# Transformer block with expert retrieval: the first tile's half rows of V in two stages, 32 blocks of V ahead, the second tile's branch sums and gate products one slot later

## The chip, the cores and the metric

The kernel runs on one core of one Trainium2 chip. The metric is the device time of one execution in microseconds; lower is better. The engines are TensorE (PE in the rows, PEld for its weight loads), VectorE (DVE), ScalarE (ACT), GpSimd (POOL) and SyncE (SP). SyncE and GpSimd issue the DMAs that matter here: SyncE those with fixed addresses, GpSimd the gathers, in which each of the 128 partitions fetches a row of its own.

## What is computed

A block on 256 tokens of width 2048 in float32: a sparse attention with three branches beside a latent attention, merged by gates and projected, and then a feed-forward layer in which every token picks its own experts. The last part is the one that matters here:

```python
def peer_ffn(h, w_q, sub_keys, u, v):
...
    qry = (h @ w_q).reshape(B, T, PEER_HEADS, 2, half)
    s = jnp.einsum('bthpd,hpnd->bthpn', qry, sub_keys).astype(jnp.float32)
    s1, i1 = lax.top_k(s[:, :, :, 0], PEER_TOPK)
    s2, i2 = lax.top_k(s[:, :, :, 1], PEER_TOPK)
...
    top_s, pos = lax.top_k(cand_s, PEER_TOPK)
    expert = jnp.take_along_axis(cand_i, pos, axis=-1)
    gate = jax.nn.softmax(top_s, axis=-1).astype(dt)
...
        act = jax.nn.gelu(jnp.einsum('cd,ced->ce', hs, u[es]))
        return jnp.einsum('ce,ced->cd', gs * act, v[es])
```

There are 8 heads and 16 picks each, so 128 picks of a token among 16384 experts. Each expert has a row of 2048 numbers in the table `u` and one in `v`. A token needs 128 dot products with rows of `u`, and a sum of 128 rows of `v` with the resulting coefficients.

## The kernel before

The tokens are two tiles of 128 (a token is a partition). The first tile goes ahead of the second: while its experts are fetched and multiplied on VectorE, TensorE does the attention and the projections of the second.

**Rows of U.** Pick k of a tile is one gather of 128 rows of 2048 numbers (1 MB) by GpSimd into a ring of `RING` places, and one VectorE operation (`dot`, line 2309), which leaves one number per token. The function `u_row` issues the gathers. There are 128 per tile, 256 in all.

**Rows of V, far half.** The sum over V is made in two ways. Columns 1024 to 2047 (the far half) are gathered: a half row is a gather of 128 x 1024 numbers (0.5 MB). Of the first tile, 64 half rows are fetched by `v0_row` of GpSimd between the rows of U of the second tile. ScalarE makes a diagonal matrix with the coefficients of the pick (`v0_diag`), and TensorE multiplies and adds up in PSUM banks 2 and 3 (`v0_row`, line 1716). The other 64 of the first tile, and the 128 of the second, are fetched after the last row of U (`v_row`), and VectorE adds them up (`v_added`, line 2354).

**Rows of V, near half.** Columns 0 to 1023 are done without a gather: the whole table is read in 128 blocks of 128 experts (512 KB), and TensorE multiplies each by a matrix that holds the coefficient of each token and expert (`A_T`, 128 x 128 x 128 numbers per tile; `block_products`, line 1725). Before this `A_T` must be made: VectorE makes so-called hot rows (`hots`, lines 2332 to 2337) from turned coefficients and indices (`turn_stats`), ScalarE scales part of them (`hot_times`), TensorE multiplies them for four tokens at a time (`a_rows`, line 1708) and ScalarE copies the result (`a_kept`). The list `BLOCKS` says which block serves which tile: the first `NB` = 24 blocks are loaded once for the first tile alone, while the second tile's `A_T` is made, and once more at the end for the second tile alone; the other 104 serve both at once. That is 152 loads.

**Order.** Each engine has its order written out by hand. VectorE, TensorE and ScalarE go through 128 slots (`SLOTS`), one for each dot of the first tile. In slots 5 to 60 they also do the attention of the second tile, in 61 to 92 the branch and output projections (two weight tiles per slot, `mix_slot`), in 93 to 99 the norm, in 100 to 116 the queries. Then come the 128 dots of the second tile in 32 groups of four; VectorE also makes one set of hot rows of the first tile per group, and TensorE does two half rows. Then hot rows of the second tile with the 24 blocks that serve one tile, and then the other blocks.

**Waits.** `u_free` counts dots done, `v_free` half rows added, `d_used` blocks used. GpSimd fetches into a place of a ring when the count shows it free. SyncE issues the blocks in order, each when its place (`Vblk`, six of them) is free. From dot 16 the dots read their second operand, `h2`, from PSUM, where ScalarE has copied it (`h2_across`).

In `second_projections` of VectorE, `merge(1, n)` adds one quarter of the branch products of the second tile and `y_gated` multiplies its output by the gates. Each waits for TensorE to finish the weight tiles of its slot.

## Time and profile before

| | us |
|---|---|
| median of three runs | 2204.44 |
| lowest and highest | 2204.02, 2207.51 |
| the profiled execution, whole time | 2207.1 |
| its span in the trace | 2205.3 |
| TensorE busy in the span | 1738.8 (79%) |
| VectorE busy | 1488.6 (67%) |
| mean DMA rate | 348 GB/s |

Shares of the whole span are a mean over stages with different limits, so the span is read by stage: which engine is busy without a pause, and at what rate DMA runs. A wait is charged to what released it last. TensorE has two clock levels, 1.2 and 2.4 GHz; the granted clock in the rows is the mean over a stretch as a part of the upper one.

### The profile page before, as it was taken

What the parts mean: (1) busy time and instruction counts of PE and PEld (TensorE: products, weight loads), DVE (VectorE), ACT (ScalarE), POOL (GpSimd) and SP (SyncE); (2) the same over time, 40 slices, a digit from 0 to 9 for tenths busy, and PEclk for the clock granted to TensorE, in tenths of its full rate; (3) what the DMA queues carried; (4) which work ended last, traced back from release to release, by engine and by line L of the source; (5) the groups of instructions that cost most, each with busy time, mean ns of one, the idle gap of its engine ahead of it and who ended that gap; (6) DMA issues with size and microseconds to landing.
All of it is one profiled execution on the core that took longest, in us unless ns stands there. A gap on an engine that the chain in (4) does not pass through costs nothing.

```text
span 2205.3 us, 15638 instructions
## 1 busy us (share of the span) xinstructions
PE 1738.8 (79%) x4869; PEld 851.7 (39%) x4869; DVE 1488.6 (67%) x2505; ACT 429.2 (19%) x993; POOL 603.3 (27%) x692
## 2 busy tenths in 40 slices
PE   5999999999999676676746714544556999999997
PEld 3444454444445344422212312222223554444442
DVE  5788556715114799955557499999998776555554
ACT  3111121123202333510111022222222630000000
POOL 4322121100000422211122134444443234434441
PEclk9999999999999655589888956777778999999999
DMA  9999969955987877899987979999998899999998
GB/s 343 367 381 397 369 241 370 381 189 212 363 308 273 360 278 267 300 369 385 357 348 317 378 286 401 398 402 400 401 401 357 306 352 398 392 385 388 390 397 326
DMA packets 183662, 768.08 MB, mean 348 GB/s; under 512 B 19584, under 2 KB 26080, under 8 KB 141468
## 3 DMA queue, kind: packets, MB, share of 16 engines
q0 software_dynamic: 92160, 503.36, 58.1%
q1 hardware_dynamic: 89524, 262.87, 32.8%
q10 hardware_dynamic: 1896, 0.86, 0.1%
q8 instruction: 39, 0.64, 0.1%
q14 instruction: 43, 0.35, 0.0%
HBM read 764.89 MB, written 2.13 MB: 348 GB/s over the span
## 4 chain that ended last, share of the span: by engine, by line
PE 51%; DVE 26%; DMA 19%; issue 3%; ACT 1%; POOL 1%; DVEq 0%; SPq 0%; ACTq 0%
PE PS L1725 19%; DVE arena L2309 16%; PE PS L1161 14%; PE PS L1617 9%; DMA arena<-in_ada_w_dram 5%; DMA arena<-in_peer_w_q_dram 4%; DMA arena<-in_w_out_dram 3%; DMA arena<-in_w_branch_nsa_dram 2%; DMA arena<-in_w_branch_mla_dram 1%; DMA arena<-in_peer_v_dram 1%; PE PS L1708 1%; DMA arena<-in_peer_u_dram,arena 1%; PE PS L1585 1%; DVE arena L1816 1%; PE PS L1223 1%
## 5 line engine op out<-in xcount | busy, mean ns | idle before, releaser
L2309 DVE CUSTOM_DVE_ANT_0 arena<-arena,PS 128x2048 f32<-128x2048 f32 x240 | 538.4, 2280 | 3.7 <-DVE topi L2180 2.9
L651 POOL DMA_INDIRECT arena<-in_peer_u_dram,arena x256 | 253.4, 990 | 839.5 <-DVE dots L2309 592.3
L1725 PE MATMUL PS<-arena 128*128 128x512 f32 x1024 | 447.7, 595 | 5.9 <-DMA arena<-in_peer_v_dram 5.8
L1617 PE MATMUL PS<-arena 128*128 128x512 f32 x688 | 326.1, 621 | 89.0 <-DMA arena<-in_peer_w_q_dram 35.8
L1161 PE MATMUL PS<-arena 128*128 128x512 f32 x720 | 320.8, 596 | 1.4 <-ACT arena L751 1.4
L1725 PEld LDWEIGHTS PS<-arena 128*128 128x128 f32 x1024 | 192.5, 191 | 243.4 <-issue 229.2
L1708 PE MATMUL PS<-arena 128*128 128x128 f32 x512 | 93.3, 343 | 216.2 <-ACT arena L1094 216.2
L2354 DVE SCALAR_TENSOR_TENSOR PS<-arena,mod_rows_sb,PS 128x1024 f32<-128x1024 f32 x127 | 163.6, 1288 | 126.4 <-DMA arena<-in_peer_v_dram,mod_rows_sb 126.3
L1617 PEld LDWEIGHTS PS<-arena 128*128 128x128 f32 x688 | 128.1, 195 | 277.2 <-issue 144.1
L1161 PEld LDWEIGHTS PS<-arena 128*128 128x128 f32 x720 | 133.9, 191 | 150.4 <-issue 145.9
L1708 PEld LDWEIGHTS PS<-arena 128*128 128x128 f32 x512 | 83.3, 245 | 254.0 <-ACT arena L1094 242.6
L651 POOL DMA_INDIRECT arena<-in_peer_v_dram,mod_rows_sb x128 | 121.0, 945 | 170.7 <-DVE PS L2354 166.8
L651 POOL DMA_INDIRECT arena<-in_peer_v_dram,causal x128 | 124.2, 970 | 154.0 <-DVE PS L2354 107.6
L1861 DVE SCALAR_TENSOR_TENSOR arena<-arena,csil 128x2048 f32<-128x2048 f32 x60 | 141.0, 2350 | 18.9 <-DMA arena<-in_ada_w_dram 17.7
L1716 PE MATMUL PS<-arena 128*128 128x512 f32 x256 | 148.7, 736 | 0.0
L1223 PE MATMUL PS<-arena 128*128 128x512 f32 (+1 forms) x320 | 134.0, 576 | 5.1 <-DVE arena L1796 5.1
L569 POOL DMA_DIRECT2D arena<-in_ada_w_dram x64 | 33.9, 530 | 291.5 <-DVE arena L1861 209.1
L2354 DVE SCALAR_TENSOR_TENSOR PS<-arena,cstat,PS 128x1024 f32<-128x1024 f32 x64 | 82.3, 1286 | 40.8 <-DMA arena<-in_peer_v_dram,causal 40.5
L1816 DVE SCALAR_TENSOR_TENSOR arena<-arena,csil 128x512 f32<-128x512 f32 x120 | 90.1, 751 | 21.4 <-DMA arena<-in_ada_w_dram 16.9
L1223 PEld LDWEIGHTS PS<-arena 128*128 128x128 f32 x320 | 60.8, 194 | 72.2 <-issue 66.4
L1716 PEld LDWEIGHTS PS<-arena 128*128 128x128 f32 x256 | 61.5, 253 | 68.0 <-issue 68.0
L1100 ACT COPY arena<-PS 128x512 f32<-128x512 f32 x64 | 66.9, 1045 | 69.3 <-PE PS L1708 69.3
(300 smaller groups left out, 1565.2 us busy)
## 6 DMA issues: line engine op xcount, KB each, us to landing
arena<-in_peer_v_dram SPq DMA_DIRECT2D x152, 512.0 KB, 6.7
arena<-in_ada_w_dram POOLq DMA_DIRECT2D x64, 1024.0 KB, 7.9
arena<-in_w_in_dram SPq DMA_DIRECT2D x112, 512.0 KB, 8.1
arena<-in_ada_w_dram POOLq DMA_DIRECT2D x64, 512.0 KB, 12.6
arena<-in_w_out_dram SPq DMA_DIRECT2D x64, 512.0 KB, 6.2
arena<-in_peer_w_q_dram SPq DMA_DIRECT2D x64, 512.0 KB, 8.0
arena<-in_w_branch_nsa_dram SPq DMA_DIRECT2D x32, 512.0 KB, 8.3
arena<-in_w_branch_mla_dram SPq DMA_DIRECT2D x32, 512.0 KB, 7.5
```

The source lines that it names most:

```text
L651: pool.indirect_dma_start(dst, None, tab, bass.IndirectOffsetOnAxis(ap=idx, axis=0)).then_inc(landed, 16)
L1100: nc.scalar.copy(A_T[t].rearrange("p i t -> p t i")[:, m4:m4 + 4, :], PS[:, 4 * t + m % 2, :].rearrange("p (t i) -> p t i", t=4)).then_inc ...
L1161: ins = nc.tensor.matmul(PS[:, bank + t, 0:cols], lhs[:, kk, t * P:(t + 1) * P], wring[:, m % WSLOTS, k, 0:cols], start=(kk == 0), stop=(k ...
L1223: ins = nc.tensor.matmul(PS[:, bank + t, 0:cols], hT[:, kk, t * P:(t + 1) * P], wring[:, m % WSLOTS, i, 0:cols], start=(kk == k1), stop=(k ...
L1617: ins = nc.tensor.matmul(PS[:, 4 + a % 2 * 2 + b, :], lhs[:, k, :], tile[:, b * NC:(b + 1) * NC], start=first, stop=last)
L1708: ins = nc.tensor.matmul(PS[:, 4 * t + m % 2, k * P:(k + 1) * P], hot2[t][m % 2][:, k, :], hot1[m % 2][:, k, :], start=True, stop=True)
L1716: ins = nc.tensor.matmul(PS[:, 2 + k, :], diag[n % 4], Vrow0[n % V0RING][:, k * NC:(k + 1) * NC], start=(n == 0), stop=(n == V0_ROWS - 1), ...
L1725: ins = nc.tensor.matmul(PS[:, 4 * t + k, :], A_T[t][:, j, :], Vblk[n % DRING][:, k * NC:(k + 1) * NC], start=(j == NB * t), stop=(j == (N ...
L1816: ins = v.scalar_tensor_tensor(out=part, in0=w, scalar=csil[:, j:j + 1], in1=part, op0=ALU.mult, op1=ALU.add)
L1861: ins = v.scalar_tensor_tensor(out=acc, in0=w, scalar=csil[:, j:j + 1], in1=acc, op0=ALU.mult, op1=ALU.add)
L2309: v.tensor_tensor_reduce(row, row, h, 1.0, 0.0, ALU.mult, ALU.add, dots[:, e:e + 1]).then_inc(u_free, 1)
L2354: ins = v.scalar_tensor_tensor(out=sums_t, in0=Vrow[n % VRING], scalar=coef_v[t][:, k:k + 1], in1=sums_t, op0=ALU.mult, op1=ALU.add)
```

## The change

The far half of V changes its place for the first tile. `V_B` = 64 half rows are now fetched, turned into diagonals and multiplied in slots 14 to 124 of the first tile's dots (`v_slot`: two in three slots up to slot 60, then one in two), into a ring of five places. The other 64 are done during the second tile's dots (`v_step`): `V_C` = 48 at three per group of four dots, in a ring of six, and then 16 at one per group, in two places. VectorE adds only the second tile's 128.

The near half: `NB` = `EARLY` + `BESIDE` = 32 + 24, so 56 blocks are loaded twice and 72 once (184 loads). The first 32 are multiplied during the second tile's dots, in the second half of its groups (two per group), and have four places and semaphores of their own. For this VectorE makes the first tile's hot rows twice as fast: two sets per group in groups 0 to 15, none in 16 to 31.

The places come from the ring of U, now `RING` = 7. `h2` stays in SBUF, and the two copies into PSUM go. The doubled index of the half rows is made by one more VectorE operation in `experts`. `merge(1, n)` and `y_gated` of VectorE come one slot later.

```diff
-RING = 8
+RING = 7
...
+        def v_slot(n):
+            return 14 + 3 * n // 2 if n < 32 else 62 + 2 * (n - 32)
+
+        def v_step(n):
+            return (n - V_B) // 3 + 3 if n < V_B + V_C else 19 + n - V_B - V_C
+
+        def v_issue(n):
+            if n < V_B:
+                return v_slot(n) + 1
+            k = n - V_B
+            return ROWS + RING + 4 + (4 * k // 3 if k < V_C else 64 + 4 * (k - V_C))
+        EARLY, BESIDE = 32, 24
+        NB = EARLY + BESIDE
...
-            sp.wait_ge(u_free, 2 * ROWS - 24)
             for n, (j, tiles) in enumerate(BLOCKS):
-                if n < 2:
-                    sp.wait_ge(v_free, V0_ROWS)
-                elif n < DRING:
+                if n < 4:
+                    sp.wait_ge(v_free, V_B + V_C - 4 + n + 1)
+                elif n < EARLY:
+                    sp.wait_ge(d_used, n - 3)
+                elif n < EARLY + 2:
+                    sp.wait_ge(v_free, ROWS)
+                elif n < EARLY + DRING:
                     sp.wait_ge(u_free, 2 * ROWS)
...
             for i in range(2 * ROWS):
                 u_row(i)
-                if i >= ROWS + RING + 4 and i % 2 == 0:
-                    v0_row((i - ROWS - RING - 4) // 2)
...
+                while n < ROWS and v_issue(n) <= i:
+                    v_row(n)
+                    n += 1
...
+                for n in range(V_B):
+                    if v_slot(n) == s + 1:
+                        v_diag(n)
...
-                    if s == mix_slot(8 * n + 7):
+                    if s == mix_slot(8 * n + 7) + 1:
                         merge(1, n)
-                    if s == mix_slot(47 + 16 * (n // 2)):
+                    if s == mix_slot(47 + 16 * (n // 2)) + 1:
                         y_gated(1, n)
...
-                    hots(nb - 4 * PH)
+                    if nb < 4 * PH + 16:
+                        hots(2 * (nb - 4 * PH))
+                        hots(2 * (nb - 4 * PH) + 1)
```

TensorE, near the end of the second tile's attention. L1367 (L1401 in the changed kernel) is a score, L1378 (L1412) turns the probabilities, L1407 and L1416 (L1441 and L1450) weigh the values. Before:

```order
L1367 MATMUL PS<-arena 128x256 x2
L1378 MATMUL PS<-ident,arena 128x128 x4
L1407 MATMUL PS<-arena 64x128 x4
L1378 MATMUL PS<-ident,arena 128x128 x4
L1416 MATMUL PS<-arena 64x128 x4
```

And after; L1708 is here the product of a half row:

```order
L1401 MATMUL PS<-arena 128x256 x2
L1412 MATMUL PS<-ident,arena 128x128 x4
L1708 MATMUL PS<-arena 128x512 x2
L1441 MATMUL PS<-arena 64x128 x4
L1708 MATMUL PS<-arena 128x512 x2
L1412 MATMUL PS<-ident,arena 128x128 x4
L1450 MATMUL PS<-arena 64x128 x4
```

Two half rows stand between the steps that hand over to ScalarE and VectorE.

TensorE, the end of the second tile's dots and the start of its own hot rows. Before, L1708 is `a_rows`, L1716 a half row, L1699 turns the statistics, and L1725 is a block's product:

```order
L1708 MATMUL PS<-arena 128x128 x4
L1716 MATMUL PS<-arena 128x512 x12
L1699 MATMUL PS<-ident,arena 128x128 x3
L1708 MATMUL PS<-arena 128x128 x8
L1725 MATMUL PS<-arena 128x512 x2
```

After, L1708 is a half row, L1762 a block's product, L1744 turns the statistics and L1753 is `a_rows`:

```order
L1708 MATMUL PS<-arena 128x512 x2
L1762 MATMUL PS<-arena 128x512 x4
L1708 MATMUL PS<-arena 128x512 x6
L1762 MATMUL PS<-arena 128x512 x12
L1744 MATMUL PS<-ident,arena 128x128 x3
L1753 MATMUL PS<-arena 128x128 x8
L1762 MATMUL PS<-arena 128x512 x2
```

Where half rows alternated with `a_rows`, one half row now alternates with two blocks, and ahead of the statistics three half rows and six blocks stand in place of the six half rows.

VectorE, between two groups of four dots in the first half of the second tile. Before, one set of hot rows (L2332 to L2337) behind the coefficients (L2225) and ahead of a dot (L2309):

```order
L2225 TENSOR_TENSOR arena<-act_g,gate 128x4
L2332 TENSOR_TENSOR arena<-causal,mod_rows_sb 128x512
L2335 TENSOR_SCALAR arena<-causal,mod_rows_sb 128x128 x2
L2337 TENSOR_TENSOR arena<-causal,mod_rows_sb 128x256
L2309 ISA arena,dots<-arena,PS 128x2048
```

After, with L2376 to L2381 the hot rows and L2353 the dot:

```order
L2274 TENSOR_TENSOR arena<-act_g,gate 128x4
L2376 TENSOR_TENSOR arena<-causal,mod_rows_sb 128x512
L2379 TENSOR_SCALAR arena<-causal,mod_rows_sb 128x128 x2
L2381 TENSOR_TENSOR arena<-causal,mod_rows_sb 128x256
L2376 TENSOR_TENSOR arena<-causal,mod_rows_sb 128x512
L2379 TENSOR_SCALAR arena<-causal,mod_rows_sb 128x128 x2
L2381 TENSOR_TENSOR arena<-causal,mod_rows_sb 128x256
L2353 ISA arena,dots<-arena 128x2048
```

A second set came in here, and the sets behind group 15 went.

## Rows read from the trace of the kernel before

**Rows 1.** The page's chain that ended last, by line.
```profile
PE PS L1725 19%; DVE arena L2309 16%; PE PS L1161 14%; PE PS L1617 9%; DMA arena<-in_ada_w_dram 5%; DMA arena<-in_peer_w_q_dram 4%; DMA arena<-in_w_out_dram 3%; DMA arena<-in_w_branch_nsa_dram 2%; DMA arena<-in_w_branch_mla_dram 1%; DMA arena<-in_peer_v_dram 1%; PE PS L1708 1%; DMA arena<-in_peer_u_dram,arena 1%; PE PS L1585 1%; DVE arena L1816 1%; PE PS L1223 1%
```

**Rows 2.** Windows: length; busy PE, PEld, DVE, ACT, POOL; clock; DMA share; GB/s.
```profile
790.00:946.00 156.00, 100.29 (x355) 64.53 (x354) 148.92 (x342) 67.49 (x171) 40.18 (x42) 0.51 0.79 279
946.00:1131.00 185.00, 132.75 (x272) 49.92 (x272) 98.41 (x160) 13.39 (x28) 31.18 (x33) 0.93 0.97 380
...
1170.00:1288.00 118.00, 69.44 (x176) 28.68 (x174) 76.05 (x110) 17.99 (x33) 26.46 (x28) 0.93 0.90 354
1293.00:1504.00 211.00, 88.52 (x227) 48.88 (x227) 201.69 (x354) 49.60 (x110) 90.56 (x94) 0.71 0.95 385
1504.00:1698.00 194.00, 100.85 (x256) 53.75 (x256) 188.15 (x297) 48.10 (x109) 86.30 (x90) 0.77 0.99 403
...
1790.00:2160.00 370.00, 370.00 (x864) 163.77 (x862) 213.19 (x166) 4.93 (x11) 157.31 (x167) 1.00 1.01 392
```

**Rows 3.** Windows of 10 us; the last column is DMA's rate.
```profile
1060.00:1070.00 10.00, 4.94 (x7) 1.68 (x6) 9.13 (x16) 0.00 (x0) 1.89 (x2) 0.67 1.01 419
...
1650.00:1660.00 10.00, 6.91 (x18) 3.20 (x18) 10.00 (x14) 2.95 (x7) 5.32 (x7) 0.83 1.02 423
...
1810.00:1820.00 10.00, 10.00 (x24) 4.37 (x23) 5.86 (x6) 0.00 (x0) 4.73 (x5) 1.00 1.03 411
```

**Rows 4.** GpSimd's gathers of U rows from 1293 to 1504 us.
```profile
L651 POOL DMA_INDIRECT arena<-in_peer_u_dram,arena x64: 939/944/1407, 1295.7 to 1498.7; - x64
...
DMA to landing us min/median/max: 5.5/9.6/14.0
```

**Rows 5.** TensorE from 1784 us to its end: start, length, line, count.
```profile
1789.56 370.96 PE L1725 MATMUL PS<-arena 128*128 128x512 f32 x864
2161.78 1.98 PE L1725 MATMUL PS<-arena 128*128 128x512 f32 x4 [1.26 <-DMA arena<-in_peer_v_dram]
...
2179.70 17.80 PE L1725 MATMUL PS<-arena 128*128 128x512 f32 x40 [0.58 <-DMA arena<-in_peer_v_dram]
```

**Rows 6.** VectorE's groups from 1790 to 2184 us: half rows of both tiles.
```profile
L2354 DVE SCALAR_TENSOR_TENSOR PS<-arena,mod_rows_sb,PS 128x1024 f32<-128x1024 f32 x127 | 163.6, 1288 | 126.4 <-DMA arena<-in_peer_v_dram,mod_rows_sb 126.3
L2354 DVE SCALAR_TENSOR_TENSOR PS<-arena,cstat,PS 128x1024 f32<-128x1024 f32 x47 | 60.6, 1289 | 40.7 <-DMA arena<-in_peer_v_dram,causal 40.5
```

**Rows 7.** VectorE: hot rows, dots, its wait until 1699 us, the first 16 dots.
```profile
1466.55 0.68 DVE L2332 TENSOR_TENSOR arena<-causal,mod_rows_sb 128x512 f32<-128x512 f32 x1
...
1467.99 2.28 DVE L2309 CUSTOM_DVE_ANT_0 arena<-arena,PS 128x2048 f32<-128x2048 f32 x1
...
1504.22 2.28 DVE L2309 CUSTOM_DVE_ANT_0 arena<-arena,PS 128x2048 f32<-128x2048 f32 x1
...
DVE arena L2309 <- DMA arena<-in_peer_u_dram,arena: 0.6, 1, 0.6
...
L2309 DVE CUSTOM_DVE_ANT_0 arena<-arena x16: 2282/2291/2293, 713.0 to 776.2; 128x2048 f32<-128x2048 f32 x16
```

**Rows 8.** The seam after the last dot, and all half-row products on TensorE.
```profile
1701.53 12.00 PE L1716 MATMUL PS<-arena 128*128 128x512 f32 x24
...
1714.41 0.69 DVE L2332 TENSOR_TENSOR arena<-causal,mod_rows_sb 128x512 f32<-128x512 f32 x1 [14.34 <-ACT mod_rows_sb L1087]
...
L1716 PE MATMUL PS<-arena x256: 592/592/1062, 1334.5 to 1712.9; 128*128 128x512 f32 x128
```

**Rows 9.** Waits of TensorE, then of VectorE, from 790 to 946 us.
```profile
PE PS L1378 <- DVE arena L2043: 28.6, 12, 4.7
...
DVE arena L2309 <- DVE topi L2180: 0.9, 5, 0.2
```

**Rows 10.** TensorE's weight tiles in the branch products; VectorE before the norm.
```profile
1023.30 1.98 PE L1617 MATMUL PS<-arena 128*128 128x512 f32 x4 [2.84 <-DMA arena<-in_w_branch_mla_dram]
1027.07 1.98 PE L1617 MATMUL PS<-arena 128*128 128x512 f32 x4 [1.78 <-DMA arena<-in_w_branch_mla_dram]
...
1136.35 1.47 DVE L2104 TENSOR_TENSOR arena<-PS,arena 128x512 f32<-128x512 f32 x2 [22.80 <-ACT arena L931]
```

More of the change, by code:

```diff
@@ L1691, in _ @@
                         turn_h2(g)
+                for n in range(V_B):
+                    if v_slot(n) == s:
+                        v_row(n)
             def turn_stats(t):
```

206 lines of the change are left out of this document (111 added, 95 removed).

## The prediction

> **What bounds the kernel now.** I read the page's chain first [rows 1]: the chain is TensorE on lines 1725, 1161 and 1617, VectorE on line 2309, and DMA. The share of an engine says little here, so I cut the span by stage [rows 2]. The stages the change touches, in that order of rows, are: attention of the second tile beside the first tile's dots (790 to 946 us), its branch and output products (946 to 1131), its queries (1170 to 1288), the second tile's dots (1293 to 1698, in two rows), the hot rows of the second tile (1698 to 1790), and the blocks of V (1790 to 2198).
> What the reader should see in each: attention is VectorE's (148.9 of 156 us busy), with DMA at only 279 GB/s. The branch and output products are DMA's (380 GB/s, share 0.97), and so are the queries in part. The second tile's dots are VectorE's (201.7 of 211, 188.2 of 194) but with DMA at 385 and 403 GB/s. The blocks are TensorE's (370 of 370) and DMA's (392) at once. What can DMA carry? In 10 us windows it reaches 419 to 423 GB/s where U rows are in it and 411 in the blocks' stage [rows 3]; I take 420 for the first kind. So the dots of the second tile have 4 to 8% of DMA left, the attention a third.
>
> **What moves.** A half row of V is 128 x 1024 floats, a block as much, each 0.524 MB; a U row is 128 x 2048, 1.049 MB [rows 6, 7]. The 128 half rows of the first tile went 64 beside the second tile's dots (through TensorE) and 64 after (through VectorE, among the blocks). Now 64 go beside the first tile's dots, 64 beside the second's, all through TensorE. Blocks whose product serves one tile only rise from 24 to 56 per tile, so 32 more blocks are loaded (+16.8 MB); the 32 extra first-tile products run in the second half of the second tile's dots. Every stage pays or gains; the end of each is what counts.
>
> **Blocks, 1790 us to the end: -62 us.** TensorE runs without a pause from 1789.56: 864 records, four to a tile-product, so 216 in 370.7 us (its tail of 0.27 off), 1.716 us each; then come 7 from 2161.78 to 2179.70, 2.56 us apart, each waiting for its block, and 10 close together [rows 5]. 216 + 7 + 10 is the 232 of the code and one before. After, these are 72 x 2 + 56 = 200: 32 fewer, 32 x 1.716 = 54.9 us. The waits: 2160.25 to 2179.70 is 19.45 us for 7 products of 1.716, so 7.4 us lost, because half rows are still coming until 2181. 175 half rows in 392.6 us is one per 2.24 us [rows 6]. Only 112 are left to do there now: 251 us, as long as the 72 double blocks (247 us). The single blocks after that need 0.524 MB per 1.716 us, 305 GB/s, and have DMA alone. So the waits go too: 62 us. What is late next is TensorE itself. Bounds: -55 (the waits stay) to -65.
>
> **The second tile's dots, first half: +23 us.** VectorE makes one set of hot rows per four dots; now two sets in each of the first 16 groups, none in the last 16. One set takes 1467.99 - 1466.55 = 1.44 us [rows 7], and VectorE has waited for nothing here (0.6 us of DMA until the very end), so 16 x 1.44 = 23.0 us. DMA must carry four U rows and three half rows per group, 5.77 MB; a group lasts 211.1/16 + 1.44 = 14.6 us, so 395 GB/s, which it does. TensorE: 24 records of half rows took 12.00 us, 2.0 us a row [rows 8], so 6 us a group more or less where it is idle for half the stage. ScalarE's scalings are no more than before, and it is 24% busy.
>
> **Second half: +14 us.** Here VectorE alone would take 193.8 - 23 = 171 us. DMA cannot follow. U rows still to be issued at dot 64 are 128 - 64 - 7 = 57, by the ring of seven: 59.8 MB. Half rows issued before the last U row: 17, 8.9 MB. Blocks: 28 of the 32 by then, 14.7 MB. In flight at its start: 9.6 us to landing [rows 4] at 395 GB/s, 3.8 MB. Together 87.1 MB, at 420 GB/s 207.5 us, against 1504.22 to 1698 = 193.8. The gain of having no hot rows is lost to DMA, and 14 us beyond it. The waits for blocks on TensorE hold up only half rows here; GpSimd's U rows queue behind a half row that waits for its place, and VectorE's dots behind those. Bounds: 424 GB/s gives +12, the 403 of the stage's own row +22. At 385, the first half's row, +32.
> The Trainium skill, "DMA: Bandwidth & Descriptors", Specifications, puts HBM for one core at about 358 GB/s. By that figure this half would take 243 us, an estimate, and the whole sum would be +28. The windows at 419 to 423 [rows 3] speak against it.
> The seam: before, six half rows ran for 12.0 us after the last dot, and VectorE waited 14.34 us for the turned statistics [rows 8]. After, two half rows and six blocks stand there, 8 x 1.716 = 13.7 us (the third half row goes earlier) plus a short wait for the last two blocks. I take 0, bounds -2 and +5.
>
> **The first tile's stages: +18 us.** (a) Attention, 32 half rows in slots 14 to 60 of 128. DMA: 16.8 MB on 279 GB/s x 156 us = 43.5 MB makes 387 GB/s, below 420: hidden. TensorE: 32 x 2.0 = 64 us at the upper clock level on 100 busy; it stands idle 28.6 us before turns alone, waiting for VectorE [rows 9], and VectorE's only waits there are for its own results. But the clock stands at 0.51 there [rows 2], and half-row matmuls were seen from 592 ns up to 1062 ns [rows 8]. New waits: behind TensorE's wait for a half row stand the next turn and score, for which ScalarE and VectorE wait; behind GpSimd's wait for a free place stand U rows, with seven slots (some 20 us) to spare. A half row is issued six slots ahead of its product, against 9.6 us to landing. I take +5, bounds 0 and +30 (see the rivals). (b) Branch and output products: 16 half rows, 8.4 MB, 20 us at 420. DMA's slack there is (420 - 380) x 185 us = 7.4 MB, but it lies where both rings are full. Where it is saturated a weight tile comes every 3.77 us [rows 10], which is a tile and a U row; one U row less in the ring saves 2.5 us. I take +8, bounds 0 and +20. (c) The branch sums and gate products one slot later: a dot that VectorE did after its wait it now does in it. Before the norm VectorE waited 22.80 us for ScalarE [rows 10] and only then did the next dot, 2.2 us: -2; elsewhere TensorE doesn't wait for these sums, 0. (d) Queries: 8 or 9 half rows, 4.5 MB, 10.7 us; slack (420 - 354) x 118 = 7.8 MB, mostly late: +5, bounds 0 and +11. (e) An added index operation per head group, the dots' second operand read from SBUF (2291 ns for the first 16, 2.28 us later [rows 7]; some 0.01 us, 240 times, part of it in DMA's time): +2. The two ScalarE copies of h2 that go were waited for by nobody: 0.
>
> **The sum.** 18 + 23 + 14 + 0 - 62 = -7 us. Against the profiled execution's own 2207.1 us that is 2200; the median of the runs, 2204.4, lies 2.7 us lower, so 2198 (rounded).
>
> **The rivals.** (1) The gaps are filled: the half rows go where DMA has less than 420 GB/s to do, and the later sums even out the rings. For it: the shares of 0.97 and 0.90 [rows 2] are not 1. Then (a), (b) and (d) cost 0, (c) and (e) cancel, and the second half costs 12: 23 + 12 - 62 = -27, which is 2177. Against: while tiles come every 3.77 us [rows 10] nothing is free.
> (2) TensorE becomes the bound of the attention. At the lower level a half row takes twice its 2.0 us, 32 x 4.0 = 128 us, with 100 already busy in 156: 72 over, if the clock never rose. It would rise at times, as beside the dots of the second tile (0.71 and 0.77 with TensorE busy 42 and 52% [rows 2]), so I price it at +25 instead of +5: 2217. It decides from the point where VectorE's first wait for a score appears.
> The Trainium skill, "TensorE: Matmul & The Clock Gate", Part 4, says that transposes don't count as activity for the clock. The attention's TensorE work is in good part transposes, and the 0.51 at 64% busy agrees; half rows are plain matmuls and would then lift it, so by that rule the attention would cost nearer +5 than +25.
> (3) DMA gives less when two queues share it: in the second half 403 instead of 420, and (b) at its bound of 20 and (d) at 9. That adds 8 + 12 + 4 = 24 to the sum, +17: 2221. For it: the blocks' stage, two queues of 4 KB rows, reaches 411 in its window and 392 on average [rows 2, 3]. Against: 1060 to 1070 us, U rows and weights, ran at 419 [rows 3].
> (4) The second half runs at the 354 GB/s of the queries' row [rows 2]: 87.1/354 = 246 us, +52 instead of +14, sum +31: 2235. Against: the stage's own 403, and its window at 423. The Trainium skill's figure for HBM, above, would come out near this.
> That the change doesn't do what it says I exclude: the orders show the half rows and blocks where it says.
>
> **How the numbers follow.** Forecast (2190 to 2208) 0.43, rival 1 0.23, rival 2 0.13, rival 3 0.18, rival 4 0.02, something between forecast and the slow rivals, around 2206, 0.01. A measurement here can tell about 0.2% from no change, 4.4 us: the line for faster is 2200.0, for slower 2208.8. The forecast case lies 0.24 below 2200 and 0.19 within; rival 1 is faster. So faster 0.47, same 0.20, slower 0.33. Range for 8 in 10: 2176 to 2222; it leaves out rival 4 and the far halves of the others' spreads.
>
> **What would show it.** Right: TensorE's last run starts about 55 us later than now (1790 + 18 + 37) and has 200 products without waits; half rows end near the last double block; dot 64 of the second tile comes 41 us later (18 + 23); from there VectorE waits for U rows and DMA stands at 415 to 420 in every window. Wrong: VectorE waits for scores in the attention; waits for blocks remain at the end; the second half has DMA below 405 while VectorE waits; the branch and output products take over 200 us instead of 185.

## The result, and the profile after

The changed kernel takes 2222.5 us (median of 3 runs, 2220.1 to 2227.1) against 2204.4 before: ratio 1.0089 with a 95% interval of 1.0056 to 1.0122. It is slower, by about 0.9%, where I had forecast 2198. The profiled execution took 2220.14 us, 13.0 more than that of before (2207.1), so 13 us is what the two traces have to explain.

The windows of the profile of the changed kernel by stage: length; busy PE, PEld, DVE, ACT, POOL; clock; DMA share; GB/s. They answer, one by one, to the six of [rows 2].

```profile
791.00:952.00 161.00, 121.56 (x475) 64.04 (x474) 152.86 (x354) 76.50 (x200) 127.85 (x66) 0.89 0.91 342
952.00:1157.00 205.00, 153.28 (x338) 58.70 (x337) 101.22 (x164) 18.06 (x44) 84.42 (x56) 0.99 1.00 403
1196.00:1314.00 118.00, 86.83 (x223) 36.55 (x221) 74.09 (x108) 17.76 (x41) 60.23 (x38) 1.00 0.99 393
1320.00:1553.00 233.00, 124.09 (x400) 77.84 (x400) 224.08 (x415) 83.50 (x171) 176.90 (x107) 0.76 0.95 374
1553.00:1769.00 216.00, 123.79 (x208) 50.90 (x208) 170.52 (x237) 21.70 (x53) 140.94 (x78) 0.75 1.02 417
1865.00:2210.00 345.00, 345.00 (x809) 152.93 (x807) 149.28 (x118) 6.67 (x17) 101.95 (x108) 1.00 0.96 362
```

The DMA engines now stand at 1.00 in the branch stage and at 1.02 in the second half of the second tile's dots, where VectorE is busy only 171 of 216 us. The waits of that half say for what (us in total, times, longest):

```profile
PE PS L1708 <- DMA arena<-in_peer_v_dram,ones: 88.0, 16, 8.1
DVE arena L2353 <- DMA arena<-in_peer_u_dram,arena: 40.0, 41, 3.6
```

Before, VectorE's wait for U rows was 0.6 us until 1699 us [rows 7]. The blocks' stage became what was forecast, one run of TensorE without a wait (compare [rows 5]):

```profile
1865.35 345.21 PE L1762 MATMUL PS<-arena 128*128 128x512 f32 x804
```

The starts of single dots (numbered 0 to 127 for the first tile, 128 to 255 for the second) cut the 13 us into parts. "Gate" is the last gate product of the second tile on VectorE.

| | before | changed | later by | this part |
|---|---|---|---|---|
| dot 0 | 713.0 | 713.9 | 0.9 | 0.9 |
| dot 60, attention over | 944.0 | 949.8 | 5.8 | +4.9 |
| gate | 1136.3 | 1162.5 | 26.1 | +20.3 |
| dot 96 | 1147.1 | 1171.0 | 23.9 | -2.2 |
| dot 128 | 1293.1 | 1319.7 | 26.6 | +2.7 |
| dot 192 | 1504.2 | 1553.5 | 49.3 | +22.7 |
| last dot over | 1698.1 | 1769.1 | 71.0 | +21.7 |
| second tile's hot rows start | 1714.4 | 1792.3 | 77.9 | +7 |
| TensorE's run of blocks starts | 1789.56 | 1865.35 | 75.8 | -2.1 |
| last block over | 2197.5 | 2210.6 | 13.1 | -62.7 |

### The profile page after: what moved, and what is told of

Read it like the earlier page. It is cut to its first block, busy times and chain, and to the rows that moved or that the text cites. A ratio compares the mean times of both kernels' runs of the same rounds, so it can differ in the third digit from the quotient of the medians.

```text
span 2218.3 us, 16306 instructions
## 1 busy us (share of the span) xinstructions
PE 1808.2 (82%) x5125; PEld 872.0 (39%) x5125; DVE 1414.8 (64%) x2447; ACT 449.1 (20%) x1055; POOL 880.8 (40%) x692
## 4 chain that ended last, share of the span: by engine, by line
PE 49%; DMA 24%; DVE 19%; POOL 4%; issue 3%; ACT 1%; SPq 0%; DVEq 0%; POOLq 0%; ACTq 0%
PE PS L1762 18%; PE PS L1195 14%; DVE arena L2353 10%; PE PS L1651 7%; DMA arena<-in_peer_u_dram,arena 6%; DMA arena<-in_peer_w_q_dram 4%; DMA arena<-in_ada_w_dram 4%; DMA arena<-in_w_out_dram 4%; POOL arena L690 4%; DMA arena<-in_w_branch_nsa_dram 2%; DMA arena<-in_w_branch_mla_dram 2%; PE PS L1257 1%; DVE arena L1860 1%; PE PS L1753 1%; PE PS L1619 1%
## 5 line engine op out<-in xcount | busy, mean ns | idle before, releaser
L690 POOL DMA_INDIRECT arena<-in_peer_u_dram,arena x256 | 438.8, 1714 | 523.5 <-DVE dots L2353 238.4
L2353 DVE CUSTOM_DVE_ANT_0 arena<-arena 128x2048 f32<-128x2048 f32 x256 | 579.1, 2288 | 65.4 <-DMA arena<-in_peer_u_dram,arena 61.7
L1762 PE MATMUL PS<-arena 128*128 128x512 f32 x1024 | 454.5, 601 | 1.5 <-DMA arena<-in_peer_v_dram 1.5
L1651 PE MATMUL PS<-arena 128*128 128x512 f32 x688 | 320.2, 606 | 82.5 <-DMA arena<-in_peer_w_q_dram 27.8
L1708 PE MATMUL PS<-arena 128*128 128x512 f32 x512 | 285.3, 697 | 108.4 <-DMA arena<-in_peer_v_dram,ones 101.4
L1195 PE MATMUL PS<-arena 128*128 128x512 f32 x720 | 319.2, 593 | 1.4 <-ACT arena L786 1.4
L1762 PEld LDWEIGHTS PS<-arena 128*128 128x128 f32 x1024 | 198.0, 195 | 247.3 <-issue 243.9
L690 POOL DMA_INDIRECT arena<-in_peer_v_dram,ones x128 | 212.8, 1662 | 89.3 <-PE PS L1708 53.7
L1651 PEld LDWEIGHTS PS<-arena 128*128 128x128 f32 x688 | 123.7, 190 | 266.6 <-issue 133.4
L1708 PEld LDWEIGHTS PS<-arena 128*128 128x128 f32 x512 | 106.7, 222 | 239.5 <-issue 122.6
L1195 PEld LDWEIGHTS PS<-arena 128*128 128x128 f32 x720 | 133.3, 190 | 149.3 <-issue 144.9
L1753 PE MATMUL PS<-arena 128*128 128x128 f32 x512 | 89.4, 341 | 107.5 <-ACT arena L1131 107.5
L608 POOL DMA_DIRECT2D arena<-in_ada_w_dram x64 | 33.8, 529 | 289.9 <-DVE arena L1905 208.9
L1753 PEld LDWEIGHTS PS<-arena 128*128 128x128 f32 x512 | 83.1, 248 | 132.2 <-ACT arena L1131 124.5
L1860 DVE SCALAR_TENSOR_TENSOR arena<-arena,csil 128x512 f32<-128x512 f32 x120 | 90.2, 752 | 20.3 <-DMA arena<-in_ada_w_dram 15.9
L1257 PEld LDWEIGHTS PS<-arena 128*128 128x128 f32 x320 | 60.5, 192 | 70.4 <-issue 64.7
L596 POOL DMA_DIRECT2D arena<-in_ada_w_dram x64 | 48.0, 755 | 88.0 <-DVE arena L1860 80.9
L2069 DVE CUSTOM_DVE_ANT_0 arena<-PS,causal 128x128 f32<-128x128 f32 (+1 forms) x96 | 30.4, 354 | 66.5 <-PE PS L1401 40.7
## 6 DMA issues: line engine op xcount, KB each, us to landing
arena<-in_ada_w_dram POOLq DMA_DIRECT2D x64, 512.0 KB, 12.5
arena<-in_peer_w_q_dram SPq DMA_DIRECT2D x64, 512.0 KB, 10.4
arena<-in_w_branch_nsa_dram SPq DMA_DIRECT2D x32, 512.0 KB, 10.9
arena<-in_w_branch_mla_dram SPq DMA_DIRECT2D x32, 512.0 KB, 10.8
```

Source lines behind the costliest of these rows:

```text
L596: pool.dma_start(place[:, :, seg, :], ada_v[:, j:j + rows_, c0:c0 + s * P]).then_inc(ada_in[n % ADA_SLOTS], 16)
L690: pool.indirect_dma_start(dst, None, tab, bass.IndirectOffsetOnAxis(ap=idx, axis=0)).then_inc(landed, 16)
L1195: ins = nc.tensor.matmul(PS[:, bank + t, 0:cols], lhs[:, kk, t * P:(t + 1) * P], wring[:, m % WSLOTS, k, 0:cols], start=(kk == 0), stop=(k ...
L1257: ins = nc.tensor.matmul(PS[:, bank + t, 0:cols], hT[:, kk, t * P:(t + 1) * P], wring[:, m % WSLOTS, i, 0:cols], start=(kk == k1), stop=(k ...
L1651: ins = nc.tensor.matmul(PS[:, 4 + a % 2 * 2 + b, :], lhs[:, k, :], tile[:, b * NC:(b + 1) * NC], start=first, stop=last)
L1708: ins = nc.tensor.matmul(PS[:, 2 + k, :], diag[n % 4], Vrow[n][:, k * NC:(k + 1) * NC], start=(n == 0), stop=(n == ROWS - 1), skip_group_c ...
```

## Where the forecast held and where not, before any experiment

Five parts came out near what was worked: attention +4.9 (+5), norm -2.2 (-2), queries +2.7 (+5), the first half of the dots +22.7 (+23), blocks -62.7 (-62). Three did not: the branch and output products +20.3 (I took 8, with 20 as the bound), the second half +21.7 (I took 14), the seam +7 (I took 0). They are 27 us above their forecasts between them, and the experiments are about them.

Two views of the stretch from 940 to 1030 us, the start of the branch stage, show where it falls behind: DMA packets, MB and share by queue, and the number of U gathers with their median time to landing, first before, then changed.

```profile
q0 software_dynamic: 2700, 19.64, 53.3%
q1 hardware_dynamic: 4286, 15.56, 45.2%
...
arena<-in_peer_u_dram,arena POOLq DMA_INDIRECT x20, 10.7
```

```profile
q0 software_dynamic: 3851, 23.38, 64.2%
q1 hardware_dynamic: 3486, 12.63, 35.7%
...
arena<-in_peer_u_dram,arena POOLq DMA_INDIRECT x20, 24.7
```

The first queue is GpSimd's gathers, the second SyncE's, here weights. Both kernels are near the 420 GB/s of the best windows (391 and 401 GB/s over this stretch); the gathers took 3.7 MB more and the weights got 2.9 MB less, which is 5.6 tiles. At the 3.77 us per tile of [rows 10] these are 21 us, an estimate.

## The experiments

Each was compared with the kernel before on the same chip. Ratios are to the kernel before, with their interval; the changed kernel's is 1.0089. Times of dots are from one profiled execution of each. How far such a time can be trusted shows where kernels share their order up to dot 128: from dot 0 to dot 128 the changed kernel took 605.8 us, h2_from_psum 606.6 and no_early_blocks 608.0, and even_load, even_load_16 and even_hots took 592.6, 594.3 and 595.3. Differences of 2 or 3 us are not told apart.

**Half rows of the branch stage not fetched (no_fetch).**

```diff
+SKIP = [m for m in range(ROWS) if 32 <= m < 48]
...
-fetch(v_halves, Vrow[n], ...)
+if n not in SKIP:
+    fetch(v_halves, Vrow[n], ...)
```

The counts of landings leave these rows out too. Their products read what lies in the places, so these rows are missing from the output.

> The changed kernel without the fetches of the 16 first-tile half rows that fall due in the second tile's branch and output products (numbers 32 to 47); their products on TensorE stay and read what lies in the places, so the output differs. The stage ended 20.3 us later in the changed kernel than its shift at the start explains, at 402 GB/s. Theory A (bytes: the DMA engines are the bound in this stage): 16 x 0.52 MB = 8.4 MB at 402 GB/s is 20.9 us off the stage, so the last gate product comes 15 to 21 us earlier and the kernel ends at about 2203 us. Rival B (TensorE's 32 extra matmuls and their waits, or GpSimd's queue, are what costs): nothing or a few us come back, 2218 to 2222 us.

Measured 2214.7 us, 1.0039 (1.0023 to 1.0055). The gate comes at 1157.9 instead of 1162.5, dot 128 at 1315.5 instead of 1319.7. Neither theory: 4 to 5 us of the stage's 20, where these rows' bytes are worth 20.9. In 951 to 1151 us DMA went down to 375 GB/s at a share of 0.96, so it carried less and was hardly faster with the rest. The weights of 940 to 1030 us stay at 12.91 MB (12.63 in the changed kernel, 15.56 before), with 21.14 MB of gathers: the weights' loss there is nearly all there without these 16 rows.

**Those rows moved to the end (half_rows_48).**

```diff
-V_B, V_C = ROWS // 2, 48
+V_B, V_C = 48, 48
+V_D = V_B + 64
...
-return 14 + 3 * n // 2 if n < 32 else 62 + 2 * (n - 32)
+return 14 + 3 * n // 2 if n < 32 else 94 + 2 * (n - 32)
...
```

Rows from `V_D` on of the first tile are added on VectorE at the end.

> The changed kernel with no first-tile half rows in the second tile's branch and output products and norm up to place 94: 32 in the attention, 16 after it (slots 94 to 124), 64 in the second tile's dots; the last 16 of the first tile go back to VectorE at the end, before the second tile's 128. The same bytes, moved from the full stage to the end, where the DMA engines of the changed kernel have nothing to fetch for the last 100 us. Theory A (a moved MB costs its time where the engines are full and nothing where they are idle): the branch stage comes back by 14 to 20 us, the queries lose 3 to 6, the end loses nothing, so 2204 to 2211 us. Rival B (the end is given by when the last half row is added on VectorE): the end grows by 16 x 1.2 us and the gain is lost: 2218 to 2224 us.

Measured 2220.9, 1.0072 (1.0054 to 1.0091): rival B's time, by another way. The start gained little, as in no_fetch (dot 64 to dot 96 took 197.9 us instead of 202.8), and the end lost about 8. VectorE's last addition, at 2153.7, was not the end. TensorE waited for blocks, from its timeline:

```profile
1864.86 262.81 PE L1765 MATMUL PS<-arena 128*128 128x512 f32 x612
2128.23 1.98 PE L1765 MATMUL PS<-arena 128*128 128x512 f32 x4 [0.56 <-DMA arena<-in_peer_v_dram]
2130.78 1.98 PE L1765 MATMUL PS<-arena 128*128 128x512 f32 x4 [0.57 <-DMA arena<-in_peer_v_dram]
```

There are eleven such waits, 5.8 us by their sum; but each of the ten short products starts 2.56 us after the one before instead of 1.716, so they cost 8.4 us, which is the whole loss. DMA has room only where no half rows are left and single blocks want 0.524 MB per 1.716 us: 305 GB/s from 2100 to 2200 us in the changed kernel. The added half rows fall ahead of that, where DMA has no room: in half_rows_48 it ran at 402 GB/s and a share of 1.02 from 2100 to 2150 us.

**h2 from PSUM in the second tile's dots (h2_from_psum).**

```diff
+nc.scalar.copy(PS[:, 4:8, :]..., h2[1]).then_inc(h2ps_ready, 1)
...
-v.tensor_tensor_reduce(row, row, h2[t], ...)
+if i == ROWS:
+    dve.wait_ge(h2ps_ready, 1)
+h = PS[:, 4:8, :]... if t else h2[0]
+v.tensor_tensor_reduce(row, row, h, ...)
```

> The changed kernel, but the second tile's dots read h2 from PSUM as in the kernel before (one ScalarE copy of it), not from SBUF. Theory A (with both operands of a dot in SBUF GpSimd's gathers take 1.7 instead of 0.95 us to issue, which puts it behind in the second half of these dots and leaves DMA engines idle in the first): the gathers are back at 0.95 to 1.0 us, the second half and the seam win 5 to 12 us, 2211 to 2217 us. Rival B (bytes alone bound these stages; GpSimd's queue has the room): gathers faster, the time within 3 us of the changed kernel's 2222.

Measured 2220.8, 1.0073 (1.0056 to 1.0089). GpSimd's issues of U rows in the first half (minimum, median, maximum in ns), changed kernel and this one:

```profile
L690 POOL DMA_INDIRECT arena<-in_peer_u_dram,arena x63: 941/1906/2757, 1322.3 to 1552.5; - x63
```

```profile
L691 POOL DMA_INDIRECT arena<-in_peer_u_dram,arena x64: 940/947/1953, 1322.3 to 1548.6; - x64
```

The gathers are back at 947 ns, and the second half took 212.3 us instead of 215.6, with 88.5 MB instead of 90.1 at the same 417 GB/s. Rival B: GpSimd had the room, and the half is bound by bytes. The two ratios can't tell 3 us apart.

**The later sums undone (sums_back).**

```diff
-if s == mix_slot(8 * n + 7) + 1:
+if s == mix_slot(8 * n + 7):
...
-if s == mix_slot(47 + 16 * (n // 2)) + 1:
+if s == mix_slot(47 + 16 * (n // 2)):
```

> The changed kernel with the second tile's branch sums and gate products back in their old slot on VectorE: the half-row part alone. Theory A (one slot later lets VectorE go to its dots instead of waiting for the last products of a group, but the stage is bound by DMA anyway): within 3 us of the changed kernel, slower if anything, the norm's part 2 us longer. Rival B (the later sums delay what hangs on them, the norm and h2): 4 to 8 us faster than the changed kernel, 2214 to 2218 us.

Measured 2224.2, 1.0085 (1.0068 to 1.0102): no difference from the changed kernel that a run can tell. The trace shows the 2 us where they were forecast: from the gate to dot 96 it is 8.5 us in the changed kernel, 10.9 here, 10.8 before. The slowdown is not that of the later sums.

**Half rows of the attention not fetched (no_fetch_attention)**, as no_fetch, with `m < 32`.

> The changed kernel without the fetches of the first 32 first-tile half rows, those of the attention; their products stay and read what lies in the places, so the output differs. From 750 to 951 us the changed kernel moves 72.0 MB, the kernel before 60.6: 11.4 more, while the 32 half rows are 16.8. Theory A (the attention takes only 11.4 of the 16.8 MB; the other 5.4 come out of the branch weights that would have landed ahead, and the branch products start behind and stay so): dot 30 comes 3 to 4 us earlier and dot 64 13 to 15 us earlier, as in the kernel before, dot 96 15 to 20 us earlier, and the kernel ends at 2200 to 2207 us. Rival B (what delays these stages is what all variants share: dots with both operands in SBUF, the ring of 7 U rows, the 32 products' own time on TensorE): 0 to 5 us, 2217 to 2222 us.

Measured 2216.3, 1.0063 (1.0042 to 1.0084). Dot 64 at 954.8, 13.4 us earlier, as theory A has it; but dot 96 only 7.3 earlier (1163.7). The weights of 940 to 1030 us got 13.53 MB, with 23.12 MB of gathers.

**Neither fetched (no_fetch_both)**, with `m < 64`.

> The changed kernel without the fetches of the first 64 first-tile half rows (those of the attention, the branch and output products and the queries); their products stay and read what lies in the places, so the output differs. Dropping the first 32 moved dot 64 from 968.2 to 954.8 and dot 96 from 1171.0 to 1163.7; dropping 16 of the other 32 moved dot 96 to 1166.5. Theory A (the half rows' transfers, in attention and branch stage alike, are all of the delay before the second tile's dots, and each part hides behind the other): dot 96 at 1147 to 1152 and dot 128 at 1293 to 1298, as before, and the end at 2194 to 2202 us. Rival B (part of the delay is from what stays: 128 more matmuls on TensorE, the ring of 7, dots from SBUF): dot 96 at 1156 or later, the end above 2205 us.

Measured 2207.1, 1.0023 (1.0011 to 1.0034). Gate 1151.0, dot 96 1159.6, dot 128 1305.8: 13.9 us of the 26.6 come back with the transfers. Rival B, then, has a part; what it is was still open, and two runs went for it. The run also shows what lifts the clock of the attention: from 791 to 952 us it is 0.88 here, with the products alone, and 0.51 in no_rows below, which has neither; VectorE is busy 153 us of the 161 in both.

**Fetched, not multiplied (no_products)**, rows 32 to 63.

```diff
-for k in range(2):
+for k in range(2) if not (32 <= n < 64) else ():
     ins = nc.tensor.matmul(PS[:, 2 + k, :], diag[n % 4], Vrow[n][:, k * NC:(k + 1) * NC],
...
+if 32 <= n < 64:
+    ins = nc.tensor.matmul(PS[:, 2, 0:8], diag[n % 4], Vrow[n][:, 0:8], start=False, stop=False,
...
```

> The changed kernel, where the half rows 32 to 63 of the first tile are fetched but not multiplied (one matmul of 8 columns stands in for the two of 512), so the output differs. It takes 32 x 1.72 = 55 us of TensorE's work out of slots 62 to 124. Theory A (TensorE executes in order, so a half row's 1.72 us there delays the branch products and with them the release of the weights' 8 places): dot 64 to 96 takes 194 to 198 us instead of 202.8, the end 2214 to 2219 us. Rival B (TensorE has room, 25 per cent of this stage idle; only the transfers count): 201 to 204 us for it, 2220 to 2224 us.

Measured 2224.1, 1.0105 (1.0071 to 1.0138), gate at 1163.0, dot 128 at 1319.8: rival B. While the transfers are there, the 55 us of these 32 products cost nothing that shows.

**Neither transfers nor products (no_rows)**, both edits for rows 1 to 63 (row 0 keeps its product).

> The changed kernel with neither transfers nor products of the half rows 1 to 63 (one matmul of 8 columns each), so the output differs; the ring of 7 U rows, the first tile's dots from SBUF and the later sums stay. Theory A (half rows' transfers and products together are the whole delay): dot 96 at 1147 to 1151, dot 128 at 1293 to 1298 us. Rival B (part of it is from what all variants share): dot 96 at 1155 or later, as in no_fetch_both (1159.6).

Measured 2200.9, 0.9986 (0.9969 to 1.0004). Gate 1146.1, dot 96 1154.7, dot 128 1297.4. Against no_fetch_both the 63 products (108 us of TensorE) cost 8.4 us at dot 128; the two ratios, 1.0023 and 0.9986, have intervals that don't meet. Against the kernel before 4.3 us are left there (7.6 at dot 96).

**h2 from SBUF in the kernel before (before_h2_sbuf).**

```diff
-h = h2[0] if i < 16 else PS[:, 4 * t:4 * t + 4, :]...
+h = h2[0] if i < ROWS else PS[:, 4 * t:4 * t + 4, :]...
```

> The kernel before, with all of the first tile's dots reading h2 from SBUF (only its first 16 do so before; the second tile's stay at PSUM). Theory A (two operands in SBUF on VectorE double GpSimd's issue of a gather, whatever else runs): the U gathers of 760 to 951 us take 1.8 to 2.0 us instead of 0.95, and, with one gather in 3.6 us, no time is lost: 2200 to 2208 us. Rival B (the doubling in the changed kernel is from the half rows queued beside them): gathers stay at 0.95 us.

Measured 2204.9, 1.0014 (0.9993 to 1.0036): no loss that a run can tell, as forecast. In the attention the gathers did not double: a median of 943 ns with a maximum of 2897, mean 1284 where the kernel before has 954. In the stages after it they did, 1907 ns against 944:

```profile
L651 POOL DMA_INDIRECT arena<-in_peer_u_dram,arena x51: 940/943/2897, 759.6 to 949.3; - x51
...
L651 POOL DMA_INDIRECT arena<-in_peer_u_dram,arena x67: 940/1907/2999, 949.3 to 1285.8; - x67
```

So neither theory is right as it stands; the last section has what decides. The gate came at 1140.2 and dot 128 at 1289.6, 4 us later and 3.5 us earlier than before. About that much one execution differs from another here, and the last 4.3 us of no_rows at dot 128 lie near it. Dot 96 is 3.9 us later here, of no_rows' 7.6, so h2 in SBUF may have a part in the branch stage; the ring of seven U rows was not tried alone. These 4 us are not settled.

**No early blocks (no_early_blocks).**

```diff
-EARLY, BESIDE = 32, 24
+EARLY, BESIDE = 0, 24
...
```

> The changed kernel with the 32 early blocks of V given up: 24 blocks beside the second tile's hot rows as before, all others at the end with one fetch for both tiles; everything of the half rows as changed. It takes 32 x 0.52 = 16.8 MB out of the second half of the second tile's dots and puts 64 matmuls x 0.43 = 27.5 us on TensorE at the end. Theory A (that half is bound by DMA at 417 GB/s, down to what VectorE needs, 169 us): the last dot comes 35 to 40 us earlier, the blocks end 27.5 us longer, 2208 to 2215 us. Rival B (the half is held by GpSimd's late gathers, which stay): 15 to 20 us there, 2228 to 2235 us.

Measured 2240.1, 1.0165 (1.015 to 1.018): slower than either theory. The second half took 182.7 us instead of 215.6, 33 less, near the 35 to 40 of theory A, and the last dot came 28.3 earlier. The end was longer by 55 us, not by 27.5: its run of blocks holds 932 records in 400.15 us.

```profile
1830.36 400.15 PE L1762 MATMUL PS<-arena 128*128 128x512 f32 x932
```

The trace has two records for a matmul of 512 columns, so 64 matmuls are 128 records, 55 us. The forecast of the change had this right (1.716 us per two matmuls, from [rows 5]); the expectation halved it. So early blocks are worth it: 33 us in the second half for 55 at the end. The seam also came back: from the last dot's end to the first added half row 19.4 us, before 19.2, changed 26.1.

**Versions that spread the bytes.** even_load: `V_B = 32` (32 half rows in the attention, none in the branch stage, 64 in the second tile's dots, 32 on VectorE at the end), `EARLY = 0`, h2 from PSUM. even_load_thin: the first 32 at `14 + 5 * n // 2`. even_load_16: even_load with `EARLY = 16`. even_load_16_16: the same with `V_B = 16` at `14 + 3 * n`, 48 at the end.

> A version that spreads the bytes by where DMA has room: 32 first-tile half rows in the attention, none in the branch and output products, 64 in the second tile's dots, 32 on VectorE at the end before the second tile's 128; no early blocks; h2 of the second tile read from PSUM. Theory A (bytes at 385 to 417 GB/s bound branch stage, second half and end): dot 96 3 to 5 us earlier than changed, last dot 40 to 45 us earlier, the end (160 half rows and 232 block matmul pairs, 151 MB against 373 us of TensorE) 30 to 36 us longer: 2205 to 2212 us. Rival B (the end is bound by DMA at 385 GB/s: 151 MB are 392 us, 47 us more than changed): 2218 to 2224 us.

> even_load with the 32 early half rows spread over slots 14 to 91, one each 2.5 slots instead of 1.5: about 19 in the attention, 13 in the branch products. Theory A (the attention's half rows push the branch weights back: their deficit of 5.4 MB goes when only 19 x 0.52 = 10 MB have to be fitted in): dot 64 10 us earlier than in even_load, dot 96 5 to 10 us earlier, 2197 to 2206 us. Rival B (the deficit is not from the attention's bytes): within 3 us of even_load.

> even_load with 16 early blocks instead of none. The run without early blocks had its last dot 28 us earlier than the changed kernel and its end 55 us longer from the first half row added on VectorE: a matmul of 512 columns is 0.86 us of TensorE here (345.21 us for 804 records, two of them to a matmul), so 32 early blocks give 55 us at the end for some 33 us in the second half of the dots. Theory A (price per block 1.0 us, gain 1.72 us until the end is bound by DMA): against even_load's 2214 the end is 27.5 us shorter, the second half 8 to 17 us longer, 2194 to 2204 us. Rival B (the end of even_load has no room: 84 MB of half rows and 82 MB of blocks at 390 GB/s are 425 us, then 463 us would be near it and TensorE waits for blocks): 2206 to 2212 us.

> even_load_16 with 16 instead of 32 first-tile half rows in the attention, one each 3 slots; the other 16 go to VectorE at the end, 48 before the second tile's 128. Theory A (the attention has room for about 11 MB, so 8.4 MB cost next to nothing there; the end is still above the 450 us that 175 MB take at 390 GB/s): dot 96 6 to 12 us earlier than in even_load_16, the end 0 to 5 us longer, 2188 to 2200 us. Rival B (the end becomes DMA-bound as in the kernel before, TensorE waits for blocks): 20 us longer end, 2200 to 2210 us.

| | us | ratio | dot 64 | dot 96 | dot 128 | last dot over | last block over |
|---|---|---|---|---|---|---|---|
| even_load | 2214.2 | 1.0045 (1.0031 to 1.0058) | 965.5 | 1162.2 | 1307.1 | 1717.0 | 2208.2 |
| even_load_thin | 2219.9 | 1.0071 (1.0057 to 1.0085) | 957.2 | 1166.3 | 1313.5 | 1723.4 | 2214.2 |
| even_load_16 | 2207.2 | 1.0012 (0.9997 to 1.0026) | 965.9 | 1160.6 | 1308.8 | 1738.2 | 2201.1 |
| even_load_16_16 | 2219.7 | 1.007 (1.0049 to 1.0092) | 959.2 | 1157.1 | 1300.7 | 1730.4 | 2204.4 |

even_load has no half row between the attention and the second tile's dots, and still dot 96 comes 7.5 us later than in no_rows (1154.7) and dot 128 9.7 us: that is the price of the attention's half rows with their products (7.7 to 10.4 us from dot 0 to dot 128, over the three kernels of this family given above). Its weights of 940 to 1030 us are 12.94 MB. Spreading them thinner (even_load_thin) put dot 64 8 us earlier, as theory A said, and dot 96 4 us later: what is not paid in the attention is paid in the branch stage. Sixteen early blocks gained 7 of the 10 to 20 us expected; that is the time of rival B, but not its reason, since TensorE ran its 331 us of blocks there without a wait. Moving 16 more half rows to the end gained 8 us at dot 128 and lost more than that: TensorE waited 15 times for blocks, 8.7 us by the waits' sum, and the end took 474.0 us instead of 462.9.

**Hot rows over 24 batches (even_hots, and even_hots_24 with V_B = 24).**

```diff
-if nb < 4 * PH + 16:
-    hots(2 * (nb - 4 * PH))
-    hots(2 * (nb - 4 * PH) + 1)
+if nb < 4 * PH + 24:
+    for h in range(4 * (nb - 4 * PH) // 3, 4 * (nb - 4 * PH + 1) // 3):
+        hots(h)
```

> even_load_16 with the first tile's 32 hot-row steps over 24 batches of the second tile's dots instead of 16 (one or two a batch). In even_load_16 dots 128 to 255 take 429 us, of which VectorE is busy 224 of 233 in the first half; the bytes of both halves are 165 MB. Theory A (the first half is VectorE's, the second has room, so work moved from one to the other gains until DMA at 410 GB/s binds): 412 to 418 us for the 128 dots, the end at 2190 to 2198 us. Rival B (the two halves are already bound by DMA or the early blocks, now fetched in a shorter stretch, hold TensorE at the end of the dots): 425 us or more, 2202 to 2210 us.

> even_hots with 24 instead of 32 first-tile half rows in the attention (every second slot), 40 on VectorE at the end before the second tile's 128. even_load_16_16 (16 of them) had dot 128 8 us earlier than even_load_16 and an end 13 us longer, where TensorE waited for blocks. Theory A (half of the rows moved gains 3 to 4 us at the start and costs at most that at the end): within 4 us of even_hots. Rival B (the end is already on DMA): 4 to 8 us slower than even_hots.

even_hots measured 2202.8, 1.0003 (0.9983 to 1.0022): as fast as the kernel before, not faster. Its 128 dots took 423.9 us against 429.4 in even_load_16: the first half won 15.8 us (218.0 instead of 233.9), the second lost 10 (205.9 against 195.5). DMA has little room in either, as its windows show, first the last 110 us of the first half, then the second half:

```profile
1416.00:1526.00 110.00, 66.84 (x184) 37.34 (x184) 105.71 (x190) 35.22 (x75) 53.99 (x56) 0.78 1.01 416
1526.00:1732.00 206.00, 103.05 (x233) 51.91 (x233) 183.75 (x280) 38.97 (x87) 71.12 (x75) 0.72 0.98 398
```

even_hots_24 measured 2208.2, 1.0019 (1.0001 to 1.0038), with dot 128 at 1300.5 and 10 waits for blocks at the end: rival B of its expectation.

## Why the prediction was wrong

**Right.** The cause of the gain (blocks -62), the price of the doubled hot rows (+23), the norm (-2). The attention's +5 came out by number; with no half row in it (no_rows) 2.2 of the 4.9 us stay, so its cause is not shown to be the one I gave. Rival 1 is out: the branch stage cost 20.3 us and not 0. Rival 2 is out: the attention's clock went up from 0.51 to 0.89, and VectorE did not wait for a score. Rival 4 is out: the second half ran at 417 GB/s. The Trainium skill's "HBM Reference", Specifications, says that a core that streams alone gets about 425 GB/s, well above its share of 358; the 417 here and the 419 to 423 of [rows 3] agree with that, and not with the 358 that I weighed.

**The first tile's stages: +18 forecast, +26.6 measured at dot 128.** By stage it is all in (b), 20.3 where I had 8. The step that failed is "16.8 MB on 43.5 MB makes 387 GB/s, below 420: hidden" in (a). The attention's own end is on time. But from 750 to 951 us DMA moved 72.0 MB where it had moved 60.6, so 11.3 more and not 16.8. The half rows themselves were fetched in time for their products; what fell back were U rows, of which 53 landed in that stretch instead of 57, and SyncE's first weights (0.39 MB on its queue instead of 1.07). They came after it, into the start of the branch stage, where both queues had run at 391 GB/s before. Nearly half of the 20.3 us is lost at once: from dot 60 to dot 64 it took 18.4 us instead of 8.9, since three dots waited for U rows (VectorE, 945 to 972 us):

```profile
DVE arena L2353 <- DMA arena<-in_peer_u_dram,arena: 9.3, 3, 3.9
```

The weights of 940 to 1030 us go with the delay of dot 96 against before: 14.72 MB and 7.6 us in no_rows, 14.31 and 12.5 in no_fetch_both, 13.53 and 16.6 in no_fetch_attention, 12.94 and 15.1 in even_load, 12.91 and 19.4 in no_fetch, 12.63 and 23.9 in the changed kernel.

The experiments split it by cause. At dot 128, no_rows stands at +4.3 against the kernel before; the attention's half rows add 9.7 (even_load); those of the branch stage and queries add 14.9 (no_fetch_attention, in which the attention's products are still there too); all together is 22.3 more than no_rows, a little less than the sum of 24.6. I had 5, 13 and 0 for the three ((c) and (e) cancel). So the attention's half rows cost nearly double, not where they are but a stage later. Those of the branch stage and queries cost 2 more than forecast, which is within the scatter. The 4.3 of no_rows, for which I had nothing, are open. The products cost nothing that shows while the transfers bind (32 of them, no_products) and 8.4 us when they don't (63 of them).

**Second half: +14 forecast, +21.7 measured.** The rate was right (417 for 420). The bytes were not: 90.1 MB, not 87.1, and the step that failed is where the count of bytes ended. It ended at the issue of the last U row. That was at 1747.8 us, and the row landed at 1766.8; up to the last dot two more half rows and three more blocks were issued, and all shared DMA. From dot 192 on GpSimd issued 58 U rows where I had 57, the 17 half rows before the last U row as worked, and 2 behind it; SyncE issued 30 blocks where I had 28. Together these are 3.1 MB more, 7.5 us at 417 GB/s. The one U row is GpSimd's lag, whose issues took 1.9 us in the first half instead of 0.95. With the issues short again (h2_from_psum) it is 57 U rows, 18 half rows and 30 blocks, and the half is 3.3 us shorter.

**Seam: 0 forecast, +7 measured.** I had counted two half rows and six blocks and a short wait. The last half row was issued only when TensorE had freed a place after the last dot:

```profile
1769.23 5.22 PE L1708 MATMUL PS<-arena 128*128 128x512 f32 x8 [4.45 <-DMA arena<-in_peer_v_dram,ones]
...
1773.00 0.94 POOL L690 DMA_INDIRECT arena<-in_peer_v_dram,ones  x1 [10.57 <-PE PS L1708]
...
1777.15 1.98 PE L1708 MATMUL PS<-arena 128*128 128x512 f32 x4 [2.71 <-DMA arena<-in_peer_v_dram,ones]
...
1792.32 0.69 DVE L2376 TENSOR_TENSOR arena<-causal,mod_rows_sb 128x512 f32<-128x512 f32 x1 [22.36 <-ACT mod_rows_sb L1124]
```

The step that failed is "two half rows and six blocks stand there" without a wait for a half row. Three half rows, not two, ran after the last dot, with 4.45 and 2.71 us of waiting, and the six blocks behind them; VectorE waited 22.4 us for the statistics, which TensorE turns after all that (14.3 before [rows 8]).

**The sum.** By stage the forecast's parts are -7 and the measured ones +13.2. Of the 20.2 between them (b) has 12.3, the second half 7.7, the seam 7; the queries (-2.3), the hot rows' stage (-2.1) and small ones give 6.8 back. The nearest rival was (3), 2221, which had (b) at its bound of 20; its reason for the second half, a lower rate, was not what happened there. Of the signs I had named for a wrong forecast one came true: over 200 us for the branch and output products (205).

## What to carry to other kernels

A stage whose mean rate stays below DMA's best does not hide what is moved into it: check how much of it lands before the stage ends, and price the rest in the next stage, at the expense of the other queue. Count the bytes of a stage up to its end, not up to the last issue that it needs: what is issued behind that still shares DMA with it. Moving bytes between stages that are near full gains little: six versions that placed them otherwise took 1.0003 to 1.0071 of the kernel before, and the best came level, with half the early blocks (each of them is fetched twice) and the hot rows spread wider. Count the records that one instruction leaves before pricing by them.

## What the runs showed of the chip

With both operands of VectorE's dot in SBUF, GpSimd's gathers took 1906 ns to issue in the median instead of 947 with one operand in PSUM, all else equal (changed kernel and h2_from_psum above). The Trainium skill's "GPSIMD Engine Reference", Specifications, says that GpSimd shares its SBUF interfaces with VectorE and contends with VectorE instructions that have two inputs in SBUF; by that rule such dots put the gathers back, and these two rows agree. It hits gathers that are issued while a dot runs, as in these rows of the changed kernel: the dot runs from 1326.44 to 1328.73, the first gather starts in it, and the second when no dot runs.

```profile
1326.44 2.29 DVE L2353 CUSTOM_DVE_ANT_0 arena<-arena 128x2048 f32<-128x2048 f32 x1
1327.63 1.91 POOL L690 DMA_INDIRECT arena<-in_peer_u_dram,arena  x1 [0.30 <-issue]
...
1329.85 0.94 POOL L690 DMA_INDIRECT arena<-in_peer_u_dram,arena  x1 [0.30 <-issue]
...
1337.85 2.29 DVE L2353 CUSTOM_DVE_ANT_0 arena<-arena 128x2048 f32<-128x2048 f32 x1
```

It holds over the whole stretch from 1320 to 1553 us. Of the gathers of both kinds there, 59 had a dot running for at least 0.8 of their first 0.9 us; they took 1788 to 2757 ns. Those that had none then had a median of 945. In h2_from_psum 61 gathers had a dot beside them in this way and took 940 to 955 ns. That also explains before_h2_sbuf: in its attention GpSimd mostly waits for a place until a dot is over, and of the gathers from 760 to 951 us only 15 had a dot beside them in this way, with a median of 1983 ns. At one gather per dot it costs no time that a run can tell (before_h2_sbuf, 1.0014); at seven gathers in four dots the two traces differ by 3.3 us of 2200, which the times of the runs can't confirm.
